# Compressed attention branch: queries one step earlier, odd heads' maximum subtracted on GpSimd, and one unread fp32 matmul per head

**Profile.** The page is one execution under the profiler, slowest core; times in us unless marked ns, Lnnn a source line. Parts: engine busy times, 40 slices in busy tenths (PEclk is TensorE's granted clock), DMA queues, the critical chain, the costliest instruction groups (busy, mean ns, idle before and its releaser), DMA issues.

```text
span 2817.4 us, 37787 instructions
## 1 busy us (share of the span) xinstructions
PE 2710.0 (96%) x14800; PEld 2199.8 (78%) x14800; DVE 1376.4 (49%) x2230; ACT 830.1 (29%) x1715; POOL 1019.2 (36%) x583
## 2 busy tenths in 40 slices
PE   8999989999999999999987899999999999999999
PEld 5777667788888888878776688888778888888887
DVE  6645643734432444372147566666555433444333
ACT  4526552211110111122136566666412111101110
POOL 5343583313321333221135344445522312333121
PEclk9999999999999999999978799999999999999999
DMA  4110001101111011121333413111210110111102
GB/s 157 45 45 16 1 31 60 60 31 60 60 47 42 30 60 60 49 101 43 112 74 67 120 50 98 50 50 50 90 60 31 60 43 16 60 60 60 45 15 90
DMA packets 32931, 161.77 MB, mean 57 GB/s; under 512 B 6679, under 2 KB 7063, under 8 KB 19687
## 3 DMA queue, kind: packets, MB, share of 16 engines
q1 hardware_dynamic: 29256, 141.92, 15.8%
q10 hardware_dynamic: 3552, 18.18, 1.6%
HBM read 140.87 MB, written 17.23 MB: 56 GB/s over the span
## 4 chain that ended last, share of the span: by engine, by line
PE 43%; DVE 4%; issue 1%; POOL 1%; ACT 1%; DMA 0%; DVEq 0%; ACTq 0%; POOLq 0%
PE ps L939 9%; PE ps L944 9%; PE ps L943 9%; PE ps L1504 5%; PE ps L1489 5%; PE ps L1479 2%; PE ps L1478 2%; PE ps L1370 1%; DVE U_lo L2030 1%; DVE PT L2628 1%; PE ps L1388 1%; PE ps L1387 1%; DVE QLM L2530 0%; PE ps L1413 0%; DVE PX L2614 0%
## 5 line engine op out<-in xcount | busy, mean ns | idle before, releaser
L939 PE MATMUL ps<-U_hi,W_hi 128*128 128x512 f32 (+2 forms) x1552 | 615.0, 396 | 32.4 <-DVE U_lo L2131 11.2
L725 POOL CAST W_hi<-W_raw 128x2048 fp32r<-128x2048 f32 x89 | 175.8, 1976 | 1203.4 <-DMA W_raw<-in_pieces 1159.1
L943 PE MATMUL ps<-U_lo,W_hi 128*128 128x512 f32 (+2 forms) x1552 | 609.5, 393 | 0.0
L944 PE MATMUL ps<-U_hi,W_lo 128*128 128x512 f32 (+2 forms) x1552 | 609.2, 393 | 0.0
L731 POOL TENSOR_TENSOR W_lo<-W_raw,W_hi 128x2048 fp32r<-128x2048 f32 x89 | 424.0, 4764 | 6.8
L514 DVE CAST hid_hi<-sqr 128x512 fp32r<-128x512 f32 x128 | 230.7, 1802 | 385.6 <-ACT sqr L495 385.3
L491 ACT ACTIVATE relu<-ps 128x512 f32<-128x512 f32 x128 | 76.5, 597 | 1118.8 <-PE ps L944 1118.8
L939 PE MATMUL ps<-hid_hi,W_hi 128*128 128x512 f32 x1024 | 398.5, 389 | 0.0
L943 PE MATMUL ps<-hid_lo,W_hi 128*128 128x512 f32 x1024 | 398.4, 389 | 0.0
L944 PE MATMUL ps<-hid_hi,W_lo 128*128 128x512 f32 x1024 | 398.3, 389 | 0.0
L523 DVE TENSOR_TENSOR H<-H,ps 128x512 f32<-128x512 f32 x256 | 176.0, 688 | 415.7 <-PE ps L944 415.1
(11 more groups left out here) (306 smaller groups left out, 3611.8 us busy)
## 6 DMA issues: line engine op xcount, KB each, us to landing
W_raw<-in_pieces SPq DMA_DIRECT2D x90, 1024.0 KB, 4.9
RSB<-es_d SPq DMA_DIRECT2D x16, 512.0 KB, 6.2
QHH<-qh_d SPq DMA_DIRECT2D x32, 256.0 KB, 4.7
RWB<-ew_d SPq DMA_DIRECT2D x16, 320.0 KB, 7.5
H<-in_xT ACTq DMA_DIRECT2D x2, 2048.0 KB, 7.2
h_d<-H ACTq DMA_DIRECT2D x1, 4096.0 KB, 13.4
W1C<-in_w1c SPq DMA_DIRECT2D x4, 1024.0 KB, 5.9
qh_d<-QHH SPq DMA_DIRECT2D x16, 256.0 KB, 2.8
```

The costliest lines, as they stand in the source:

```text
L725: nc.gpsimd.tensor_copy(W_hi[:, k, :], W_raw[:, k, :]).then_inc(split_hi, 1)
L939: m = mm(o, a_hi, b_hi, start=first, stop=False)
L943: mm(o, a_hi, b_lo, start=False, stop=False)
L944: return mm(o, a_lo, b_hi, start=False, stop=last)
```

**Starting point.**

| what | us |
|---|---|
| time, median of 3 runs | 2822.05 (2820.39 to 2823.04) |
| profiled execution: time, span | 2819.26, 2817.4 |
| TensorE busy, mean granted clock | 2710.0, 0.974 of full |
| first `turn_q` of the compressed branch starts at | 1438.20 |
| bias of head 0 starts at, bias of head 15 starts at | 1446.39, 1560.61 |
| one bias of 128x504 (L2549), one maximum (L2552), mean | 0.682, 0.678 |
| copy of a head's turned probabilities (L1899), mean | 1.006 |
| output copy of a pair (L1906), two instructions, one case | 1.06 |
| four fp32 matmuls of `cmp_weigh` at full clock, one case | 1.93 |

**Computes.**

```python
s = jnp.einsum('bqghd,bngd->bghqn', qi, ck).astype(jnp.float32) * scale
s = s + tab[t5_bucket(qpos[:, None] - cend[None, :])].transpose(2, 3, 0, 1)
valid_c = cend[None, :] <= qpos[:, None]
s = jnp.where(valid_c, s, NEG_INF)
p_c = jax.nn.softmax(s, axis=-1) * jnp.any(valid_c, axis=-1)[:, None]
o_c = jnp.einsum('bghqn,bngd->bqghd', p_c.astype(cv.dtype), cv)
imp = jnp.einsum('bghqn,nm->bgqm', p_c, ov)
...
score = jnp.where(valid_s & forced, FORCE_SCORE, jnp.where(valid_s, imp, -1.0))
_, idx = lax.top_k(score, n_top)
```

**Patch.**

`turn_q`, scores and bias keep their work, but VectorE takes the low part of head n+1 ahead of the bias of head n. Odd heads' maximum is subtracted on GpSimd (`below_max`), after which ScalarE takes the exponential of all 504 columns in one instruction. Probabilities lie in five buffers instead of three, and are turned three steps behind instead of two. The first four units of the selected attention's scores, and the choice for group 1, move into the end of the loop; the mask has a buffer for each group. `unread` issues one full fp32 matmul (128 rows, 64 columns of weights, 512 columns moved) for each head and three ahead of the loop; it writes a half of a PSUM bank from which nothing is read.

```diff
-        MT16 = at("MT16", A0 + 13056, [NSEL, S])
+        MT16 = [at("MT16_%d" % k, o, [NSEL, S]) for k, o in enumerate((A0 + 13056, W0 + 12288))]
...
-        PC = at("PC", W0 + 12288 + 2432, [P, 3, NT, NCMP])
+        PC = [at("PC%d" % k, o, [P, NT, NCMP]) for k, o in enumerate([W0 + 12288 + 2432 + 504 * k for k in range(3)]
+                                                                     + [B0 + 14848, B0 + 14848 + 504])]
...
+            def below_max(hd):
+
+                pool.wait_ge(e_max, hd + 1)
+                p = PC[hd % 5][:]
+                nc.gpsimd.tensor_tensor(p, p, cmax(hd).unsqueeze(2).to_broadcast([P, NT, NCMP]), ALU.subtract).then_inc(e_sub, 1)
...
+                if n < NH and max_on_pool(n):
+                    below_max(n)
...
+                if hd >= HPG:
+                    pe.wait_ge(i_tpev, 2 if hd == NH - 1 else 1)
...
+                if pair == HPG - 1:
+                    pe.wait_ge(i_dve, 4 + 2 * NT + 1)
...
-                pe.wait_ge(e_tpev, NH if g else HPG + 1)
+                pe.wait_ge(e_tpev, NH - 1 if g else HPG)
...
-                pe.wait_ge(e_o, HPG * (g + 1))
+                pe.wait_ge(e_o, NH - 2 if g else HPG)
...
-            turn_q(0)
-            for n in range(NH + 3):
-                if n == 0:
-                    cmp_scores(n)
-                if n + 1 < NH:
-                    turn_q(n + 1)
-                if 0 < n < NH:
-                    cmp_scores(n)
-                if n >= 4 and n % 2 == 0:
-                    cmp_weigh(n // 2 - 2)
-                if 2 <= n < NH + 2:
-                    cmp_turn(n - 2)
-                if n == HPG + 2:
-                    imp_turn(0)
-                if n == HPG + 3:
-                    imp_sum(0)
-                if n == HPG + 5:
-                    imp_mask(0)
-            imp_turn(1)
...
+            def unread(count):
+
+                for _ in range(count):
+                    mm(ps[DK:P, 5, :], ident[:, 0:DK], cs[:, 0:HALF], start=True, stop=True)
+
+            unread(3)
+            turn_q(0)
+            for n in range(NH + 4):
+                if n == 0:
+                    cmp_scores(n)
+                if n < NH:
+                    unread(1)
+                if n + 1 < NH:
+                    turn_q(n + 1)
+                if 0 < n < NH:
+                    cmp_scores(n)
+                if n >= 5 and n % 2:
+                    cmp_weigh((n - 5) // 2)
+                if n == NH + 2:
+                    imp_sum(1)
+                if 3 <= n < NH + 3:
+                    cmp_turn(n - 3)
+                if n == HPG + 2:
+                    imp_turn(0)
+                if n == HPG + 4:
+                    imp_sum(0)
+                if n == HPG + 6:
+                    imp_mask(0)
+                if n == NH + 1:
+                    imp_turn(1)
+                if n > NH:
+                    if n < NH + 3:
+                        scores(2 * (n - NH) - 2)
+                        scores(2 * (n - NH) - 1)
+                    else:
+                        imp_mask(1)
...
+                elif s in FIRST:
+                    pe.wait_ge(e_o, NH)
...
-            pe.wait_ge(e_o, NH)
-            scores(0)
-            scores(1)
-            imp_sum(1)
-            scores(2)
-            scores(3)
-            imp_mask(1)
...
-            q_high(0)
-            for n in range(NH + 3):
-                if n + 1 < NH:
-                    q_high(n + 1)
-                if n < NH:
-                    act.wait_ge(e_max, n + 1)
-                    for t in range(NT):
-                        m = A(PC[:, n % 3, t], PC[:, n % 3, t], ACT.Exp, bias=cmax(n)[:, t:t + 1], scale=-1.0)
-                    m.then_inc(e_exp, 1)
-                if 2 <= n < NH + 2:
-                    cmp_turned(n - 2)
-                if n >= 4 and n % 2 == 0:
-                    cmp_out(n // 2 - 2)
-                if n == HPG + 2:
-                    imp_turned(0)
-                if n == HPG + 5:
-                    mask_turned(0)
-            imp_turned(1)
...
+            q_high(0)
+            for n in range(NH + 4):
+                if n + 1 < NH:
+                    q_high(n + 1)
+                if n < NH:
+                    p = PC[n % 5]
+                    if max_on_pool(n):
+                        act.wait_ge(e_sub, (n + 1) // 2)
+                        A(p[:], p[:], ACT.Exp, scale=-1.0).then_inc(e_exp, 1)
+                    else:
+                        act.wait_ge(e_max, n + 1)
+                        for t in range(NT):
+                            m = A(p[:, t], p[:, t], ACT.Exp, bias=cmax(n)[:, t:t + 1], scale=-1.0)
+                        m.then_inc(e_exp, 1)
+                if 3 <= n < NH + 3:
+                    cmp_turned(n - 3)
+                if n >= 5 and n % 2:
+                    cmp_out((n - 5) // 2)
+                if n == HPG + 2:
+                    imp_turned(0)
+                if n == HPG + 6:
+                    mask_turned(0)
+                if n == NH + 1:
+                    imp_turned(1)
+                    expo(0)
+                    expo(1)
+            mask_turned(1)
...
-            expo(0)
-            expo(1)
-            mask_turned(1)
             expo(2)
             expo(3)
-            act.wait_ge(i_sv, 32)
+            act.wait_ge(i_sv, 16)
...
-                if hd >= 3:
-                    dve.wait_ge(e_acc, hd - 2)
-                    dve.wait_ge(e_tp, hd - 2)
+                if hd >= 5:
+                    dve.wait_ge(e_tp, hd - 4)
...
             q_low(0)
-            for n in range(NH + 3):
+            for n in range(NH + 1):
+                if n + 1 < NH:
+                    q_low(n + 1)
                 if n < NH:
                     cmp_bias(n)
-                if n + 1 < NH:
-                    q_low(n + 1)
-                if 1 <= n <= NH:
+                if n >= 1:
                     cmp_norm(n - 1)
-                if n == HPG + 3:
+                if n == HPG + 4:
                     choose(0)
```

More of the change, by code:

```diff
@@ L282, in build_program @@
         t_sv = [sem("q_saved0"), sem("q_saved1")]
-        e_qk, e_add, e_max, e_exp, e_norm, e_acc, e_gated, e_tp, e_tpev, e_pv, e_o = (
-            sem("c_" + x) for x in "qk add max exp norm acc gated tp tpev pv o".split())
+        e_qk, e_add, e_max, e_sub, e_exp, e_norm, e_acc, e_gated, e_tp, e_tpev, e_pv, e_o = (
+            sem("c_" + x) for x in "qk add max sub exp norm acc gated tp tpev pv o".split())
         i_tp, i_tpev, i_mm, i_dve, i_mtr, i_mtrev, i_sv = (
@@ L396, in mixed, with max_on_pool @@
             return ZQ[:, :, c * P:(c + 1) * P]
+        def max_on_pool(hd):
+            return hd % 2 == 1
         def chunks(U, par=None):
@@ L673, in save_mask @@
                 sp.wait_ge(i_mtrev, g + 1)
-                nc.sync.dma_start(mk_d[g], MT16[:]).then_inc(i_sv, 16)
+                nc.sync.dma_start(mk_d[g], MT16[g][:]).then_inc(i_sv, 16)
             load_bias(0)
@@ L868, in add_up @@
                 if hd % HPG == 0:
-                    nc.gpsimd.tensor_copy(PACC[:, g], PC[:, hd % 3]).then_inc(e_acc, 1)
+                    nc.gpsimd.tensor_copy(PACC[:, g], PC[hd % 5][:]).then_inc(e_acc, 1)
                 else:
                     pool.wait_ge(e_acc, hd)
-                    nc.gpsimd.tensor_tensor(PACC[:, g], PACC[:, g], PC[:, hd % 3], ALU.add).then_inc(e_acc, 1)
+                    nc.gpsimd.tensor_tensor(PACC[:, g], PACC[:, g], PC[hd % 5][:], ALU.add).then_inc(e_acc, 1)
             def gate_p(hd):
                 pool.wait_ge(e_acc, hd + 1)
-                p = PC[:, hd % 3]
+                p = PC[hd % 5][:]
                 nc.gpsimd.tensor_tensor(p, p, GATE[:, ::-1, hd * 3:hd * 3 + 1].to_broadcast([P, NT, NCMP]), ALU.mult
@@ L1395, in cmp_turn @@
                     pe.wait_ge(e_tpev, hd)
-                if hd > HPG:
-                    pe.wait_ge(i_tpev, 1)
+                if hd >= HPG:
+                    pe.wait_ge(i_tpev, 2 if hd == NH - 1 else 1)
                 if hd > HPG + 3:
@@ L1400, in cmp_turn @@
                 for t in range(NT):
-                    m = nc.tensor.transpose(ps[0:NCMP, 4 + t // 4, t % 4 * P:t % 4 * P + P], PC[:, hd % 3, NT - 1 - t, :], ident)
+                    m = nc.tensor.transpose(ps[0:NCMP, 4 + t // 4, t % 4 * P:t % 4 * P + P], PC[hd % 5][:, NT - 1 - t, :], ident)
                 m.then_inc(e_tp, 1)
@@ L1917, in mask_turned @@
                 act.wait_ge(i_mtr, g + 1)
-                if g:
-                    act.wait_ge(i_sv, 16 * g)
-                A(MT16[:], bank(4, 2)[0:NSEL, :], ACT.Copy).then_inc(i_mtrev, 1)
-            q_high(0)
-            for n in range(NH + 3):
-                if n + 1 < NH:
-                    q_high(n + 1)
-                if n < NH:
-                    act.wait_ge(e_max, n + 1)
-                    for t in range(NT):
-                        m = A(PC[:, n % 3, t], PC[:, n % 3, t], ACT.Exp, bias=cmax(n)[:, t:t + 1], scale=-1.0)
-                    m.then_inc(e_exp, 1)
```

(12 more changed lines are left out.)

**Estimate beforehand.** A series loop through ScalarE was to bound each head. Start +8 to +11 us and heads -4 put the last bias about 6 later; with the tail 28 instead of 32, the sum is +2: 2824 us, between 2804 and 2837.

**After the run.** The kernel needs nearly the same time, 0.2% less.

The changed kernel takes 2817.57 us (median of 20 runs) against 2822.86 us of the kernel before in 20 runs beside it: a ratio of 0.998, 95% interval 0.9971 to 0.9988. That is 5.3 us less. In a second set of runs the ratio was 0.997 (0.9956 to 0.9984). The profiled execution took 2813.47 us.

The account below looks back on a forecast made before the run.

Parts of the forecast that it names:

- The end: From last bias to the loop's first scores: some 28 us instead of 32, with TensorE idling and falling to half clock.
- strongest other side: Clock full to the branch's end, loop overlapping better, near 6.3 us a head, tail 22 us: about 2802 us.
- The start: Ahead of the heads, three unread matmuls and the first bias's wait for head 1's low part cost +8 to +11 us.
- A head's loop: Compressed branch: a series loop through ScalarE costs 7.0 us for an even head, about 7.7 for an odd one.
- the two durations that the forecast set for odd heads: Odd heads in the compressed branch: GpSimd subtraction 1.0 us, single exponential about 0.6 us.
- The heads together: 15 heads of the compressed branch: an average of some 7.3 us replaces 7.6, so -4 us.
- The unread matmuls: First heads: full clock returns soon after the start, removing about 2 us from each of some seven heads.
- Behind the branch: After layer 1's compressed branch: no change, as the change acts only in that branch, 1438 to 1592 us.

**Why the prediction was wrong, and what set the time.**

The forecast was 2 us more than before: a start that is 8 to 11 us longer, heads that save 4 us, an end that saves 4 us, and nothing anywhere else. Measured are 5.3 us less in the median. In the traces the start is 9.1 us longer, the heads take 1.2 us more, the end 10.3 us less, and what lies behind the branch 4.8 us less. So two steps failed on the side that decided the sign, the end and the part behind the branch, and one, the heads, failed the other way and hid much of it.

In ratios the measured 0.998 is the balance of three parts. Unread matmuls alone, on the kernel before, give 0.9969, some 9 us less. The new loop over the heads on top of them, with the old order of the end, gives 1.0032: some 18 us more. The new order of the end then takes some 15 us off.

The main cause that the time ends below the kernel before, and not above it as forecast, is the end of the branch, in its new order and at full clock. There TensorE works on the first attention scores while ScalarE copies the turned sum of the second group; from the last head's bias to the first scores behind the second mask it takes 21.5 us instead of 31.8. With that order alone put back the kernel took 2828.94 us, slower than before. Most of the 10.3 us is TensorE's clock: the new order without the unread matmuls ran at half clock and took 29.07 us. The end does not make the branch shorter than before, though (155.07 against 155.00 us): it pays for the start and the heads, and what is left in the traces comes behind the branch.

- **The end, forecast at 28 us instead of 32: the step that failed.** The forecast gave 4 us for the changed order and took it that TensorE would fall to half clock, as no unread matmul stands there. It measured 21.55 and 21.53 us in two traces, at full clock from 1570 to 1590 us. The forecast's 28 us is what the same order takes at half clock: without any unread matmuls it measured 29.07 us. So the order's share was seen well for half clock, and the clock was called wrongly. Scores at 0.40 us for each 512 columns instead of 0.63, weighings at 1.93 instead of 3.68 and block sums and turnings at half their time make the 7 us. The forecast had named this end (22 us, clock full) as its strongest other side, but with heads of 6.3 us and a time of 2802 us; of these only the end came. The page "TensorE: Matmul & The Clock Gate" of the Trainium skill, section "HAM oscillation — how this bites in real kernels", shows a kernel whose clock goes up and down because TensorE waits inside its loop, and restructures the loop so that it stays busy. The traces agree: with the old order of the end put back TensorE waits six times for over 1 us between 1570 and 1590 us (three times in the changed kernel), has half clock from 1584 us on, and the end takes 33.17 us. The order alone does not hold the clock: the same order ran at half clock without the unread matmuls, and also with them when the bias was taken ahead of the low part (28.77 us). What decides between the two is not settled.
- **The start, forecast 8 to 11 us longer: right.** It is 9.1 us longer (18.07 against 8.97 to the first bias). One unread matmul takes 1.07 us at full clock and 1.97 at half, forecast 0.9 and 1.8. Removing them all shortens the start by 5.6 us, and taking the bias ahead of the low part by 7.3 us; the second means that head 0's bias no longer waits for head 1's queries.
- **A head's loop, forecast at 7.0 us (even) and 7.7 (odd): right in kind, 0.4 us too long.** Heads 4 to 8 measured 6.57 and 7.34 us in turn. With the bias taken ahead of the low part they went to between 5.65 and 6.65. The loop through ScalarE's high part is real. The two durations that the forecast set for odd heads held: the subtraction on GpSimd took 1.03 us for 1.0, the single exponential 0.62 for 0.6.
- **The heads together, forecast at 4 us less than before: wrong in sign.** 15 heads took 115.45 us against 114.22. Four intervals of 9.50, 12.57, 9.61 and 9.89 us were missing from the sum, together 13.8 us over four of 6.95 (the mean of 6.57 and 7.34); the average of 7.6 before, with which it was compared, held that kernel's own long intervals (9.76, 9.63 and 9.70 among them). Without unread matmuls these are there too (9.54, 9.83, 9.60, 9.69). One is at half clock (9.50), one holds the first block choice on VectorE (9.61), and in the last the turning of the first mask waits 5.94 us for a copy. The longest is the turning of the first group's sum, which stands in TensorE's queue behind a turning whose copy ScalarE makes only after the next head's exponentials. ScalarE and TensorE there:

```profile
1524.14 2.01 ACT L1966 ACTIVATE PC<-PC,sums 128x63 f32<-128x63 f32 x8 [2.65 <-DVE sums L2580]
...
1526.06 1.00 ACT L1925 ACTIVATE PTC<-ps 63x1024 f32<-63x1024 f32 x1
...
1527.20 1.94 PE L1437 MATMUL ps<-cs,PACC 128*63 128x128 f32 x8 [4.25 <-ACT PTC L1925]
...
1529.18 1.02 ACT L1939 ACTIVATE PAT<-ps 63x1024 f32<-63x1024 f32 x1 [2.12 <-PE ps L1437]
...
1530.97 1.94 PE L1383 MATMUL ps<-cs,STQ 128*128 128x128 f32 x8
...
1532.95 1.12 ACT L1918 ACTIVATE QHH<-ps,sm 128x1024 fp32r<-128x1024 f32 x1 [2.75 <-PE ps L1383]
```

  TensorE is idle for 4.25 us until the copy that ends at 1527.06, comes back at half clock (1.94 us), and only then turns the next queries (1530.97), so that their high part starts at 1532.95. The same page of the Trainium skill, section "The mechanism", says of matmuls that they start and end in program order. The trace agrees: ready work behind the waiting turning did not pass it.
- **The unread matmuls, forecast to bring back the clock of the first heads: right for the old loop, idle in the new.** Added alone to the kernel before they gave 2812.9 us, 0.9969, at least as much as the whole change; heads 1 and 2 fell from 8.01 us to 6.37 and 7.47. In the changed loop the first heads take 5.65, 5.52 and 7.45 us without them and 5.66, 5.37 and 7.59 with them, so a faster TensorE does not shorten them; that the loop through ScalarE and VectorE sets their pace is read from the waits, not tested. What the unread matmuls win there is the clock of the end (7.5 us), after a cost of 8.6 us in the start and the heads.
- **Behind the branch, forecast at nothing: 4.8 us less, the other step that failed.** The forecast had it that the change acts only in the branch. The branch of the changed kernel is as long as before (155.07 against 155.00 us in the traces). 2.2 us come in the attention loop, whose first steps no longer run at half clock; all six traces with the new loop over the heads show it (414.7 to 414.9 us for the attention loop), and the two with the old one do not (416.9 both). 2.7 us come in the output projection, where TensorE keeps its full clock over a pause of 2.6 us after which it had half clock before. Both traces of the changed kernel have PEclk at 1.00 throughout that projection; each of the five variants shows a value of 0.74 to 0.92 in some 10 us of it. Why the clock stays up there only in this kernel is not settled. Nor is how often it does: the traced execution is one of seven in 20 with a mean granted clock of 0.984 or more, and the other thirteen took 2817.1 us or more.

On the old loop the unread matmuls gave as much as the whole change, but in the changed kernel they do not carry the gain alone: with all of them in place and the old order of the end it is slower than the kernel before (1.0032). That they are worth nothing does not hold well either: without them the changed kernel takes 2818.79 us, 0.9992, with an interval that holds 1. With the bias taken ahead of the low part the branch was 4.5 us shorter, but 3.8 us went again behind it, at half clock in the output projection, and the median came to 0.9992. Not tested is the new order of the end on the old loop.

**What to carry to other kernels.**

Price a stretch whose work is short and dependent twice, at either clock of TensorE: here the same order of the end took 21.5 us at full clock and 29.1 us at half, and a forecast at half clock missed 7 us. Look at the clock behind the changed stretch too, where nothing was edited: 4.8 us of the traces lay there. Put a rare step of the pipeline (a group's sum, a mask) where its input has been copied already; a loop that was laid out for the common head gave 14 us away at four places. Before keeping a package of changes, try each part on the old code: the unread matmuls, alone, did at least as well as all together.

**What the runs showed of the hardware.**

- Without unread matmuls the changed kernel regained full clock too: PEclk was 0.50 from 1440 to 1470 us, with TensorE busy for 12.41 of 15 us in the second half, and 0.92 from 1470 to 1485.
- In one place an unread matmul cost more than its own time: at the turning of the first sum the interval was 12.57 us with it and 9.83 without, where the matmul took 1.97 us. Over all 15 intervals the unread matmuls cost 3.0 us.
- The same instructions behind nearly the same pauses, 2.0 and 2.6 us long, in the output projection ran at full clock in some kernels and at half clock in others: the 512 columns behind the second pause took 0.80 us in the kernel before and 0.50 in the changed one, whose code there is the same.
